# Steps 1 to 5 in an order of their own in an eight-core hybrid encoder layer

## The diff under test

Steps 1 to 5 get an `early_step` on TensorE, ScalarE and VectorE. On TensorE the output projection of block k-1 comes behind the logits of block k (it stood between the q, k and v projections), and the second norm's product of block k-2 comes behind v, a step later than before. On ScalarE the exponentials follow each other, and the squares of the second norm come at the end. On VectorE x2, the denominators and the attention normalisation move with them, the gates' chain stands ahead of the attention normalisation, and the modulation of the next input goes last. The mixed activations and the squares get other buffers. The sum over the partitions is one f32 product where the split into bf16 parts stood, for the first norm up to block 7 and for the second up to block 4. Step 6 starts its tile FFN at point 5 of 16 and takes the lagging second norm of block 4. The diff also renames semaphores and drops two waits in the setup; that part is left out here.

```diff
@@ -134,6 +134,8 @@
         gz = sb("gz", [128, 4, 8], F32); lf = sb("lf", [128, 4, 4], F32)
         G = sb("G", [128, 20], F32)
         E = [sb("E%d" % i, [128, 20], F32) for i in range(2)]
+        mixE = uT[:, 24:26, :].rearrange("p a b -> p (a b)").rearrange("p (c t) -> p c t", t=128)
+        sqE = PmA[:, :, :].rearrange("p a b -> p (a b)").bitcast(F32)
         sqp = [sqf[:, :], wout[:, 0:2, :].rearrange("p a b -> p (a b)").bitcast(F32)]
         rsp = [PmA[:, 2 * i:2 * i + 2, :].rearrange("p a b -> p (a b)").bitcast(F32) for i in range(2)]
 
@@ -148,6 +150,11 @@
         hTk = lambda k: hT[k % 2][:, :, 0:Tk(k)]
         tile_of = lambda k: (k - 1) // 4
         place = {}
+        early = lambda k: 1 <= k <= 5
+        parts1 = lambda i_: i_ >= 8
+        parts2 = lambda k: k >= 5
+        mix_of = lambda k: mixE if k <= 5 else mixT
+        sq2_of = lambda k: sqE if early(k + 1) else sqf[:, :]
...
                 return u, []
-            n = len(FL[u]) * (16 * q + x) // 64
+            n = 0 if k == 6 and x < 5 else len(FL[u]) * (16 * q + x) // 64
             a = pos.get(u, 0)
...
                 pb = ring(("n1", i_), "a_rs1", 2 * i_ + 1)
+                if not parts1(i_):
+                    e.matmul(pb[:, 0:T], lhsT=ones_f[:, :], rhs=rs1[:, 0:T], start=True, stop=True).then_inc(S("p_n1"), 1)
+                    return
                 for s in range(3):
...
                 pb = ring(("n2", k), "a_rs2", 2 * k + 1)
+                if not parts2(k):
+                    e.matmul(pb[:, 0:T], lhsT=ones_f[:, :], rhs=rs2[:, 0:T], start=True, stop=True).then_inc(S("p_n2"), 1)
+                    return
                 for s in range(3):
...
-                        i = e.matmul(pb[:, cc * 128:cc * 128 + T], lhsT=wout[:, kc, c * 128:(c + 1) * 128], rhs=mixT[:, kc, 0:T], start=(kc == 0), stop=(kc == KC - 1))
+                        i = e.matmul(pb[:, cc * 128:cc * 128 + T], lhsT=wout[:, kc, c * 128:(c + 1) * 128], rhs=mix_of(k)[:, kc, 0:T], start=(kc == 0), stop=(kc == KC - 1))
...
             ring_state["at"] = 0
 
+            def early_step(k):
+                aq(k)
+                gates_c(k)
+                mt(k - 1)
+                qk(k, C_Q, "q", "a_q", "p_q")
+                qk(k, C_K, "k", "a_k", "p_k")
+                vv(k)
+                if early(k - 1):
+                    n2(k - 2)
+                qtr(k)
+                scores(k)
+                oo(k)
+                ktr(k)
+                n1(ni(k + 2), 128)
+                lg(k)
+                if k == 1:
+                    e.wait_ge(S("d_wout"), 1)
+                wo(k - 1, 0)
+                wo(k - 1, 1)
+                state(k)
+                ffn(k, 9)
+                num(k)
+                ffn(k, 10)
+                akvg(k + 1)
+                ffn(k, 11)
+                gates_a(k + 1)
+                pv(k, 0)
+                pv(k, 1)
+                ffn(k, 13)
+                kt(k + 3, 128)
+                ffn(k, 14)
+                gates_b(k + 1)
+                ffn(k, 16)
+
             for k in range(NBLK + 6):
                 main = k <= NBLK
+                if early(k):
+                    early_step(k)
+                    continue
                 if k == 0:
                     e.wait_ge(S("ld_winb"), 16)
                 if main:
@@ -576,9 +626,9 @@
                     qk(k, C_Q, "q", "a_q", "p_q")
                 ffn(k, 2)
                 if 1 <= k <= NBLK + 1:
-                    if k == 1:
-                        e.wait_ge(S("d_wout"), 1)
                     wo(k - 1, 0)
+                if early(k - 1):
+                    n2(k - 2)
                 if main:
                     qk(k, C_K, "k", "a_k", "p_k")
                 ffn(k, 3)
...
                 e.wait_ge(S("d_x2"), 2 * k + 2)
+                if early(k + 1):
+                    e.wait_ge(S("p_pv"), 2 * (k + 1) + 2)
+                    act(sq2_of(k)[:, 0:8 * T].rearrange("p (t c) -> p c t", c=KC), x2v(k), AF.Square, "a_sq2")
+                    return
                 sq_free()
-                act(sqf[:, 0:8 * T].rearrange("p (t c) -> p c t", c=KC), x2v(k), AF.Square, "a_sq2")
-                last["sq"] = ("d_q2", k + 1)
+                act(sq2_of(k)[:, 0:8 * T].rearrange("p (t c) -> p c t", c=KC), x2v(k), AF.Square, "a_sq2")
+                last["sq"] = ("d_q2", k - 4) if parts2(k) else ("d_r2", k + 1)
 
             def rstd2(k):
...
                 e.wait_ge(S("p_mt"), k + 1)
-                act(mixT[:, :, 0:T], bank(place[("mt", k)]).bitcast(BF16).rearrange("p (c t) -> p c t", t=128)[:, :, 0:T], AF.Copy, "a_mt")
+                act(mix_of(k)[:, :, 0:T], bank(place[("mt", k)]).bitcast(BF16).rearrange("p (c t) -> p c t", t=128)[:, :, 0:T], AF.Copy, "a_mt")
 
...
                 if q == 0:
                     e.wait_ge(S("a_krs"), 2 * k + 4)
+                    if early(k - 1):
+                        e.wait_ge(S("d_r2"), k - 1)
                 sc = 1.0 if k == 0 and ti == 0 else rks[0:Tb, ks, kv:kv + 1]
                 pp = pairs[place[("lg", k, kv)]][0:Tb, :, 256 * ti:256 * ti + 256].rearrange("p b (a t) -> p b a t", t=128)[:, :, :, 0:T]
...
             kts(2, 3, TS)
 
+            def early_step(k):
+                aq_sq(k)
+                gates_e(k)
+                mt(k - 1)
+                aq_rs(k)
+                e.wait_ge(S("ld_xb%d" % (k % 2)), 16 * ((k + 2 + 1) // 2))
+                sq1(ni(k + 2), x1v(k + 2), 128)
+                cbf(k)
+                qk(k, "q", qT, "p_q", "a_q", 1.0)
+                qk(k, "k", kT, "p_k", "a_k", KSCALE)
+                if early(k - 1):
+                    rstd2(k - 2)
+                gate_exp(k)
+                kp(k)
+                ex(k, 0)
+                rstd1(ni(k + 2), 128)
+                ex(k, 1)
+                ex(k, 2)
+                ex(k, 3)
+                gate_sig(k)
+                ffn(k, 9)
+                ssq(k)
+                ffn(k, 10)
+                e.wait_ge(S("d_gt"), 7 * (k + 1) + 1)
+                gates_ln(k + 1)
+                fac(k)
+                akv(k + 1, ("akv", k + 1), "p_akv", k + 2, slot(k + 1), 128)
+                ffn(k, 12)
+                krs(k + 1, slot(k + 1), 128)
+                ffn(k, 13)
+                kts(k + 3, slot(k + 1), 128)
+                sq2(k - 1)
+                ffn(k, 16)
+
             for k in range(NBLK + 6):
                 main = k <= NBLK
                 end = 1 <= k <= NBLK + 1
+                if early(k):
+                    early_step(k)
+                    continue
                 if main:
                     aq_sq(k)
...
+                if early(k - 1):
+                    rstd2(k - 2)
                 if main:
                     qk(k, "k", kT, "p_k", "a_k", KSCALE)
...
                     e.wait_ge(S("d_h1"), i_)
-                red(rs1[:, 0:T], sqf[:, 0:8 * T].rearrange("p (t c) -> p t c", c=KC), ALU.add, "d_q1")
-                e.wait_ge(S("d_q1"), i_ + 1)
-                split([rb1[:, s, 0:T] for s in range(3)], rs1[:, 0:T], "d_s1", "d_r1")
+                red(rs1[:, 0:T], sqf[:, 0:8 * T].rearrange("p (t c) -> p t c", c=KC), ALU.add, "d_q1" if parts1(i_) else "d_r1")
+                if not parts1(i_):
+                    return
+                e.wait_ge(S("d_q1"), i_ - 7)
+                split([rb1[:, s, 0:T] for s in range(3)], rs1[:, 0:T], "d_sp", "d_r1")
 
             def h1(i_, x, dst, T):
...
                     e.wait_ge(S("d_h2"), k)
-                red(rs2[:, 0:T], sqf[:, 0:8 * T].rearrange("p (t c) -> p t c", c=KC), ALU.add, "d_q2")
-                e.wait_ge(S("d_q2"), k + 1)
-                split([rb2[:, s, 0:T] for s in range(3)], rs2[:, 0:T], "d_s2", "d_r2")
+                red(rs2[:, 0:T], sq2_of(k)[:, 0:8 * T].rearrange("p (t c) -> p t c", c=KC), ALU.add, "d_q2" if parts2(k) else "d_r2")
+                if not parts2(k):
+                    return
+                e.wait_ge(S("d_q2"), k - 4)
+                split([rb2[:, s, 0:T] for s in range(3)], rs2[:, 0:T], "d_sp", "d_r2")
 
             def h2(k):
...
             e.wait_ge(S("d_flag"), 3)
 
+            def early_step(k):
+                gates_g(k)
+                aq_red(k)
+                aq_norm(k)
+                cr(k)
+                if early(k - 1):
+                    r2(k - 2)
+                r1(ni(k + 2), 128)
+                vprime(k)
+                qts(k)
+                mask(k)
+                if early(k - 1):
+                    h2(k - 2)
+                    h2g(k - 2)
+                pm(k, 0)
+                e.wait_ge(S("p_o"), k + 1)
+                h1(ni(k + 2), x1v(k + 2), hTk(k + 2), 128)
+                pm(k, 1)
+                x2(k - 1, 0)
+                pm(k, 2)
+                pm(k, 3)
+                chat(k)
+                x2(k - 1, 1)
+                gates_z(k + 1)
+                den(k)
+                ffn(k, 10)
+                mix(k)
+                gates_nf(k + 1)
```

(28 more changed lines are left out.)

## The program it belongs to

```python
h = rmsnorm(x, g_norm1) * (1 + sc1) + sh1
z = h @ w_in      # mLSTM q,k,v,o | input and forget gates | attention q,k,v
aq, ak = rmsnorm(aq, g_q), rmsnorm(ak, g_k)
h_m, attn, state = mixers(mq, mk, mv, log_i, log_f, aq, ak, av, sinks)
h_m = rmsnorm(h_m, g_mlstm_out) * jax.nn.sigmoid(mo)
x = x + ga1 * (jnp.concatenate([h_m, attn], -1) @ w_out)
h2 = rmsnorm(x, g_norm2) * (1 + sc2) + sh2
u = jnp.square(jax.nn.relu(h2 @ w_up))
x = x + ga2 * (u @ w_down)
```

## Where the time went without the edit

| | before |
|---|---|
| median of 3 runs | 1825.98 us |
| profiled execution | 1828.84 us, span of the shown core 1827.3 us |
| TensorE busy | 1675.5 us (92%) |
| VectorE busy | 1016.2 us (56%) |
| ScalarE busy | 814.8 us (45%) |
| DMA moved | 260.11 MB, mean 142 GB/s |

### Its profile

The page is one execution under the profiler, slowest core; times in us unless marked ns, Lnnn a source line. Parts: engine busy times, 40 slices in busy tenths (PEclk is TensorE's granted clock), DMA queues, the critical chain, the costliest instruction groups (busy, mean ns, idle before and its releaser), DMA issues.

```text
span 1827.3 us, 38861 instructions; the slowest of 8 cores (1817.5 to 1827.3 us)
## 1 busy us (share of the span) xinstructions
PE 1675.5 (92%) x13683; PEld 982.3 (54%) x13683; DVE 1016.2 (56%) x2805; ACT 814.8 (45%) x1532; POOL 96.8 (5%) x180
## 2 busy tenths in 40 slices
PE   1689977776999999999999999999999999999996
PEld 0345535665556555555565555555555555555443
DVE  4267656775655565556555655565556556554210
ACT  4577634553553355335533553455345434542210
POOL 2110011010000000000000000000000000000000
PEclk9999987887999999999999999999999999999998
DMA  9899768698334433343235333523353345224543
GB/s 193 194 202 214 162 103 218 126 200 230 105 105 128 152 130 105 128 153 125 105 128 165 113 105 128 173 105 105 128 174 106 105 132 169 92 88 150 175 152 124
DMA packets 49548, 260.11 MB, mean 142 GB/s; under 512 B 5712, under 2 KB 9712, under 8 KB 25680
## 3 DMA queue, kind: packets, MB, share of 16 engines
q1 hardware_dynamic: 25872, 172.79, 29.6%
q0 software_dynamic: 23488, 84.84, 21.2%
HBM read 260.99 MB, written 34.48 MB: 162 GB/s over the span
## 4 chain that ended last, share of the span: by engine, by line
PE 77%; DMA 9%; ACT 5%; DVE 4%; issue 4%; POOL 1%; DVEq 0%; ACTq 0%; POOLq 0%; SPq 0%
PE psp L499 24%; PE psp L477 20%; PE psp L242 14%; PE psp L461 6%; PE psp L328 6%; DMA sb_h2T<-w_ada 2%; DMA wdn_s<-sb_uT 2%; ACT sb_uT L629 2%; DMA wdn_s<-sb_fs 2%; ACT sb_PmA L629 1%; DMA sb_fs<-wup_s 1%; PE psp L441 1%; DMA sb_xr<-xp 1%; PE psp L429 1%; DMA sb_fs<-wdn_s 1%
## 5 line engine op out<-in xcount | busy, mean ns | idle before, releaser
L477 PE MATMUL psp<-sb_h2T,sb_fs 128*128 128x512 bf16 x2048 | 474.5, 380 | 7.6 <-DMA sb_fs<-wup_s 7.6
L499 PE MATMUL psp<-sb_uT,sb_fs 128*128 128x512 bf16 x2048 | 471.5, 379 | 0.9 <-DMA sb_fs<-wdn_s 0.8
L477 PEld LDWEIGHTS psp<-sb_h2T,sb_fs 128*128 128x128 bf16 x2048 | 192.4, 98 | 212.2 <-issue 13.6
L499 PEld LDWEIGHTS psp<-sb_uT,sb_fs 128*128 128x128 bf16 x2048 | 192.6, 98 | 206.7 <-issue 5.2
L968 DVE SCALAR_TENSOR_TENSOR sb_xr<-psp,sb_modT,sb_xr 128x128 f32<-128x128 f32 (+1 forms) x320 | 120.0, 425 | 290.2 <-PE psp L461 147.7
L629 ACT ACTIVATE sb_uT<-psp 128x512 bf16<-128x512 f32 x288 | 171.6, 596 | 242.4 <-PE psp L477 230.3
L242 PE MATMUL psp<-sb_win,sb_hT 128*128 128x512 bf16 (+3 forms) x1056 | 231.2, 364 | 19.1 <-ACT sb_PmA L629 18.5
L958 DVE TENSOR_TENSOR sb_uT<-sb_uT 128x512 bf16<-128x512 bf16 x256 | 108.2, 423 | 190.9 <-ACT sb_uT L629 188.7
L242 PEld LDWEIGHTS psp<-sb_win,sb_hT 128*128 128x128 bf16 (+1 forms) x1056 | 103.1, 100 | 127.2 <-issue 35.2
L629 ACT ACTIVATE sb_sq<-sb_xr 128x1024 f32<-128x1024 f32 x48 | 99.1, 2064 | 126.2 <-DVE sb_rs L978 95.5
L328 PE MATMUL psp<-sb_hT,sb_win 128*128 128x128 bf16 (+1 forms) x2112 | 126.5, 218 | 2.5 <-DVE sb_GA L958 2.5
(11 more groups left out here) (221 smaller groups left out, 1804.7 us busy)
## 6 DMA issues: line engine op xcount, KB each, us to landing
sb_fs<-wup_s SPq DMA_DIRECT2D x64, 1024.0 KB, 6.0
sb_fs<-wdn_s SPq DMA_DIRECT2D x64, 1024.0 KB, 6.5
sb_xr<-xp SPq DMA_DIRECT2D x8, 2048.0 KB, 14.1
sb_xb<-xmb SPq DMA_DIRECT2D x32, 512.0 KB, 8.6
ym<-sb_xr POOLq DMA_DIRECT2D x64, 256.0 KB, 5.7
sb_xr<-xm POOLq DMA_DIRECT2D x12, 1024.0 KB, 8.0
sb_fs<-w_ada POOLq DMA_DIRECT2D x24, 256.0 KB, 21.3
sb_h2T<-w_ada POOLq DMA_DIRECT2D x24, 256.0 KB, 26.2
```

The lines of the kernel that those rows point to most:

```text
L477: i = e.matmul(pb, lhsT=fs[q % 2][:, kc, (s % 4) * 128:(s % 4 + 1) * 128], rhs=h2T[u % 2][:, kc, :], start=(kc == 0), stop=(kc == KC - 1))
L499: i = e.matmul(pb, lhsT=w[:, j, :], rhs=uT[:, j, :], start=(j == 0), stop=(j == 31))
```

## Timing with the edit

The edit saved 1.3% of the run time.

The changed kernel takes 1802.55 us, the median of 4 runs (1801.19 to 1804.98), against 1825.9 us before: ratio 0.9869, 95% interval 0.9856 to 0.9882, or 23.4 us less. The profiled execution's slowest core has a span of 1801.1 us (1827.3 before); all eight spans lie between 1790.7 and 1801.1 us.

A forecast was written before the change was run, and what follows sets the result against it. The prediction took the fixed-length slab copies to bound the stretch up to step 6's FFN, and TensorE behind it. An 8 us earlier copy start plus 8.9 us of step 6 projections gave 17 us: 1809 us, range 1800 to 1817.

The forecast's parts named there:

- The length of the copies is fixed: FFN slab copies, from step 2's first freed slab (332.8 us) to the last store (434 us): length taken as fixed, about 100 us.
- 8 us earlier: Copy chain's start moves by savings ahead of it: 1 to 2 us before step 1, 4 to 5 in it, about 2 in step 2.
- 1 to 2 us: Ahead of step 1: the time expected to be saved there, part of the 8 us by which the slab copies start earlier.
- Step 6's projections, 8.9 us, lie in the stall: Step 6: q, k, v and output projections (8.9 us) run before its first FFN group, inside the slab stall instead of behind it.
- The prediction's floor: Whole kernel: if the FFN slabs do not come earlier at all, 9 us of gain are left.
- Savings in steps 3 to 5 do not count: Steps behind the copies' start: the copy chain moves only by what is saved before its start, together 8 us.
- A step of about 26 us: Step 4, 30.8 us long: of 6.5 us without TensorE work, four to five go, leaving about 26 us.
- The danger named in the prediction: Steps 1 to 5: later denominators and mixing lengthen each next transpose's wait beyond the saving, ending at 1832 us; slower 0.02.

## Review

### Why the prediction was right, and where a term was off

The prediction was 1809 us, range 1800 to 1817; 1802.55 us was measured. The direction held, and so did the mechanism in the main; the gain was 23.4 us in place of 17, as terms of the sum were too small. Two steps of the argument were only partly right: that step 6's projections are worth their own length by themselves, and that nothing saved in steps 3 to 5 counts.

**The main cause.** Up to the first tile FFN group of step 6, two chains run side by side: TensorE's steps 0 to 5, and GpSimd's copies of the FFN weight slabs (f32 to bf16 through SBUF and back to HBM), which start when the decode tokens' FFN frees a slab in step 2. The change shortens the first, starts the second 12.8 us earlier (331.2 to 318.4 us, mean of the cores), and puts step 6's projections ahead of the FFN where both meet. The first tile FFN group starts at 428.4 us in place of 444.2, and the fifth ends at 437.2 in place of 463.9, 26.7 us earlier. Behind that TensorE is the limit (on the slowest core it is busy for 39.26 of 40.00 us from 460 to 500 us), and the lead stays to the end: the mean span of the cores fell by 27.1 us, from 1822.4 to 1795.3. The new order is one half of it: with the old order kept and all else of the change in place the kernel takes 1814.06 us, so 11.8 of the 23.4 us come without the order and 11.5 with it.

**"The length of the copies is fixed": held, to 3.3 us.** 98.0 us before, 94.7 us after, 93.0 to 95.5 us in the four other kernels with whole loads. With ten of the sixteen slab loads halved they last 68.9 us, and the changed kernel takes 1790.47 us, 12.1 us less than with them whole, while the kernel before gains only 4.0 us from the same cut. So the copies hold back the changed kernel far more than the one before. A wait of 4.57 us for the first FFN slab before has become 0.55 us, but step 5 now waits 3.5 to 7.5 us (5.6 us on the average of the cores) for the last w_down slab of the decode FFN. The Trainium skill, page "DMA: Bandwidth & Descriptors", section "Issuing engines are not separate DMA queues", says that transfers of all issuing engines run on the same 16 DMA engines and interleave; the trace of the kernel before agrees: SyncE's first 1 MB slab, issued at 436.06 us, 2.1 us behind GpSimd's last store and together with a second slab, was in use 11.6 us later (447.67 us), where the median of all such loads is 6.0 us.

**"8 us earlier": mis-sized, it was 12.8.** Step 1 (28.4 to 23.8 us, so 4.6) and step 2 up to the copies (2.3) came as forecast. Ahead of step 1, 1 to 2 us were forecast and 5.9 came. Most of that is the f32 product in place of the three bf16 parts: with the old order kept in steps 1 to 5, step 1 began at 279.4 us in place of 284.6. Two waits shrank, and with one of them slow matmuls went. In the part ahead of step 0 the kernel before has, on its slowest core:

```profile
238.63 0.33 PE L257 MATMUL psp<-sb_PmA,sb_ones_b 128*128 128x128 bf16 x3 [2.92 <-DVE sb_PmA L958]
238.79 5.30 PE L242 MATMUL psp<-sb_win,sb_uT 128*128 128x512 bf16 x16
...
268.23 0.33 PE L257 MATMUL psp<-sb_PmA,sb_ones_b 128*128 128x128 bf16 x3 [2.63 <-DVE sb_PmA L958]
```

On the average of the cores the wait ahead of the norm's product fell from 2.92 to 1.31 us, and the sixteen 512-column matmuls behind it from 5.26 to 3.62 us; on the slowest cores their granted clock was 0.68 and 1.00. The wait of step 0's norm product fell from 2.51 to 0.71 us. The forecast gave no working for its 1 to 2 us; each of these three terms alone is 1.6 to 1.8 us. About 1.4 of the 5.9 us is scatter: in the three profiled kernels with the parts step 1 begins at 283.7 to 284.6 us, in the five with the f32 product at 278.7 to 280.1, 4.5 us apart on the average. The two setup waits that the change drops were not tried alone.

**"Step 6's projections, 8.9 us, lie in the stall": the right size, but not on its own.** The time from the start of the first FFN group to the end of the fifth went from 19.8 us to 8.8 us, 11.0 us less: the projections, and a first group at full clock (3.3 to 3.6 us for its eight matmuls before, 1.8 after). But with the late FFN alone put into the kernel before the time fell only by 2.7 us (1822.63 us against 1825.33), since the stall it fills was 4.57 us: the first FFN group then began 4.8 us later, at 448.9 us. The prediction's floor, 9 us left even if the slabs do not come earlier, stood on this term; it needs the steps to be shorter too. The two parts need each other, and the prediction added them as if they were independent.

**"Savings in steps 3 to 5 do not count": half right.** The full change keeps step 5 at 32.5 us (32.9 before), as forecast. But with the new order in steps 1 and 2 only the kernel takes 1808.49 us, about 6 us more than with all five, as TensorE then reaches the FFN behind the slab (no wait, 434.2 us). With it in 3 to 5 only it takes 1807.91 us, and in none 1814.06 us. The order of the five steps is worth 11.5 us, and step 3 gives part of it (30.8 to 27.3 us). In the full change TensorE meets the slab within 1 us only because the same copies had already held it in step 5.

**"A step of about 26 us": right where the copies do not press.** Steps 1 and 2 take 23.8 and 25.1 us, steps 3 to 5 take 27.3, 29.8 and 32.5 us. With the loads halved the last three fall to 24.4, 27.9 and 26.6 us. The waits that go are the ones named: for the norm's parts, ahead of the state product and ahead of the next key/value/gate projection.

In the profiled executions the terms add up to 12.8 (start) + 3.3 (shorter copies) - 0.4 (from the last store's issue to the FFN, 15.0 to 15.3 us) + 11.0 = 26.7 us, which fits the mean spans of the cores (27.1 us less) and the slowest ones (1827.3 to 1801.1 us, 26.2). The timed medians give 23.4 us; the profiled execution of the kernel before (1828.84 us) lay 2.9 us above its median, so part of the 26.7 us is scatter, and in which term it lies is not shown.

The danger named in the prediction, that the denominators and the mixing behind the next projection make new waits, came true in small: there is one, 0.6 us a step before the key transpose (for VectorE's mixed output), and no step is longer than before.

### What to carry to other kernels

Where an idle engine meets a transfer chain, ask what starts the chain: work saved ahead of its start moves everything, work saved beside it counts only until the chain is the later of the two. A reorder that fills a stall is worth at most the stall by itself, and more once other work has been shortened so that the stall would grow. A quick test for a hidden transfer bound is to halve the bytes: here it moved one kernel by 12.1 us and the other by 4.0 us.

### What the runs showed of the hardware beyond that

- A wait can cost twice. In the part ahead of step 0, behind a 2.92 us wait, sixteen 128x512 matmuls took 4.80 to 6.46 us on seven cores of the kernel before and 3.62 us on the eighth; behind a wait of 1.31 us they took 3.62 us on all eight cores of the changed kernel. The first FFN group behind the slab stall took up to 3.57 us for eight, 0.45 us each, and in the run of forty behind a short wait 0.22 us each (8.79 us); on the slowest cores the granted clock was 0.54 and 1.00. These are the two clock levels, 1.2 and 2.4 GHz. The Trainium skill, page "TensorE: Matmul & The Clock Gate", section "Wait — 56ns, not 53.3ns?", gives 426.7 and 215.7 ns from start to start at 512 columns; the trace agrees.
- The sum over the partitions as one f32 product of 128 columns shows as two matmul records and takes 0.46 us, against 0.33 us for three bf16 products; the split into parts on VectorE took about 1.3 us.
- In new-order steps TensorE pauses in the middle of a small FFN group, between matmuls with no semaphore between them (2.39 us in step 4 on the slowest core, at an "issue" in the view). The traces point to late instructions. The changed kernel has 25 such pauses of 0.4 to 2.7 us in steps 3 to 5 of its eight cores, 4.6 us a core, and every one ends 1.1 to 1.6 us after a 16 KB packet of the queue that the profile names "instruction" (q8) has landed; the packet ahead of the 2.39 us pause lands at 376.56 us, the pause ends at 377.82. These packets come 6 to 17 us apart there. With halved slab loads 9 pauses are left, 1.3 us a core, all behind such a packet. The old order, with its longer waits for semaphores, has none over 0.4 us in the kernel before. No run changed the supply of instructions alone, so the cause is read from these times and not tried.
- So the slab copies held the changed kernel in two ways. Halving the loads took away the waits for w_down slabs (5.9 us a core; one core had a second one) and 3.2 us a core of these pauses, and the 0.55 us ahead of the FFN; together 9.7 us, as much as the first FFN group came earlier (428.4 to 418.7 us).
